# Cross-attention's scores from halves: three single-rate products in place of one fp32 product, and where the halves are made

## What was changed

The scores become three fp32r products of halves each (24 matmuls per head where 8 fp32 products stood). `qc` is replaced by `qc_h`, which ScalarE writes in the place of `qc` (scaled, type fp32r), and `qc_l`, which VectorE makes from the bank and `qc_h` in one scalar_tensor_tensor per chunk (`query_low`). The keys' halves are `kc_h` (one ScalarE copy of 128x2048, ahead of `vc_h`) and `kc_l` (one VectorE subtraction of 128x2048). TensorE now waits for `kc_l` before head 0's scores, where it waited for the transfer; and for the low halves of the queries, where it waited for ScalarE's copy. Three semaphores of an earlier part of the program are used again and get longer names.

```diff
 def head_scores(h):                                   # TensorE
     if h == 0:
-        pe.wait_ge(s["params_landed"], done.at("params_landed", 16 * (6 + 4 + 3)))
+        pe.wait_ge(s["decay_masked_or_keys_low"], done.at("decay_masked_or_keys_low", 1))
     else:
         pe.wait_ge(s["probs"], done.at("probs", NT * h))
-    pe.wait_ge(s["evacuated"], done.at("evacuated", 2 * h + 2))
+    pe.wait_ge(s["chunk_products_or_query_split"], done.at("chunk_products_or_query_split", 2 * h + 2))
     for t in range(NT):
+        tk = slice(t * P, t * P + P)
         for k in range(2):
-            mm(ps[:, t // 2, MEM * (t % 2):MEM * (t % 2) + MEM], qc[:, h % 2, k, t * P:t * P + P],
-               kc[:, 2 * h + k, :], k == 0, k == 1, "scores" if (t % 2 and k == 1) else None)
+            three_t(ps[:, t // 2, MEM * (t % 2):MEM * (t % 2) + MEM], qc_h[h % 2][:, k, tk],
+                    qc_l[h % 2][:, k, tk], kc_h[:, 2 * h + k, :], kc_l[:, 2 * h + k, :], k == 0, k == 1,
+                    "scores" if (t % 2 and k == 1) else None)
...
 for p in range(1, 4):                                 # TensorE, the pairs of the projection
     if p >= 2:
-        pe.wait_ge(s["evacuated"], done.at("evacuated", 2 * p))
+        pe.wait_ge(s["chunk_products_or_query_split"], done.at("chunk_products_or_query_split", 2 * p))
...
 def queries(h):                                       # ScalarE
     for c in range(2):
         product(2 * h + c)
-        act.activation(qc[:, h % 2, c, :], ps[:, (2 if h else 0) + c, :], ACT.Copy, scale=256 ** -0.5)\
-           .then_inc(s["evacuated"], 1)
+        act.activation(qc_h[h % 2][:, c, :], ps[:, (2 if h else 0) + c, :], ACT.Copy, scale=256 ** -0.5)\
+           .then_inc(s["cb_products_or_query_high"], 1)
...
 landed(6 + 4 + 3)
+act.activation(kc_h[:, :, :], kc[:, :, :], ACT.Copy).then_inc(s["decayed_or_keys_high"], 1)
 act.activation(vc_h[:, :, :], vc[:, :, :], ACT.Copy).then_inc(s["hi_ready"], 1)
...
+def query_low(h):                                     # VectorE
+    for c in range(2):
+        dve.wait_ge(s["cb_products_or_query_high"], done.at("cb_products_or_query_high", 2 * h + c + 1))
+        dve.scalar_tensor_tensor(qc_l[h % 2][:, c, :], ps[:, (2 if h else 0) + c, :], 256 ** -0.5,
+                                 qc_h[h % 2][:, c, :].bitcast(F32), ALU.mult, ALU.subtract)\
+           .then_inc(s["chunk_products_or_query_split"], 1)
+
+def first_low():
+    query_low(0)
+    dve.wait_ge(s["decayed_or_keys_high"], done.at("decayed_or_keys_high", 1))
+    dve.tensor_tensor(kc_l[:, :, :], kc[:, :, :], kc_h[:, :, :].bitcast(F32), ALU.subtract)\
+       .then_inc(s["decay_masked_or_keys_low"], 1)
+
-residual_gain()
+residual_gain(between=first_low)        # between the four multiplications and the four additions
...
 for h in range(X_HEADS):
     head_softmax(h)
     if h == 0:
         ...                                           # vc_l
     else:
         head_low(h - 1)
+    if h + 1 < X_HEADS:
+        query_low(h + 1)
     turned_low(h)
```

More of the change, by code:

```diff
@@ L105 @@
     "cumulated", "decay_in", "decays", "tokens_x",
-    "cb_products", "decay_masked", "decay_exp", "decayed",
-    "chunk_products", "state_ready",
+    "cb_products_or_query_high", "decay_masked_or_keys_low", "decay_exp", "decayed_or_keys_high",
+    "chunk_products_or_query_split", "state_ready",
     "gate_in", "gate_exp",
@@ L390, in build @@
     sc3 = place("sc3", [P, 2, NT, MEM], F32, 72)
+    qc_h = [place(f"qc_h{i}", [P, 2, T], F32R, at) for i, at in enumerate((24, 8))]
+    qc_l = [place(f"qc_l{i}", [P, 2, T], F32R, at) for i, at in enumerate((28, 12))]
+    kc_h = place("kc_h", [P, KD, MEM], F32R, (first_consts_at - arena) / KB)
+    kc_l = place("kc_l", [P, KD, MEM], F32R, 32)
     pt_h = place("pt_h", [P, 2, T], F32R, 80)
@@ L1124, in _ @@
                     if c >= 1:
-                        pe.wait_ge(s["decayed"], done.at("decayed", j - 1))
+                        pe.wait_ge(s["decayed_or_keys_high"], done.at("decayed_or_keys_high", j - 1))
                     mm(ps[:, g, 0:P], xc1[:, 4, tk], cz[:, g, tk])
@@ L1129, in _ @@
                         mm(ps[:, 2 + g, h * P:h * P + P], dt_a[:, col:col + 1].broadcast_to([P, P]), consts["tri"],
-                           inc="cb_products" if h == 3 else None)
+                           inc="cb_products_or_query_high" if h == 3 else None)
                 if c >= 1:
@@ L1140, in _ @@
                 for g in range(S_GROUPS):
-                    pe.wait_ge(s["decayed"], done.at("decayed", 2 * c + g + 1))
+                    pe.wait_ge(s["decayed_or_keys_high"], done.at("decayed_or_keys_high", 2 * c + g + 1))
                     for h in range(4):
@@ L1144, in _ @@
                         mm(ps[:, 4, q:q + HD], lm[:, g, h, :], xdt[:, c, q:q + HD],
-                           inc="chunk_products" if (h == 3 and g == 1) else None)
+                           inc="chunk_products_or_query_split" if (h == 3 and g == 1) else None)
             pe.wait_ge(kv_out, 8)
@@ L1554, in _ @@
                 rows_t(oh3, ol3, KD, ready=heads_for, late=(lambda: head_transposes(3), lambda: head_values(3)))
-                done.passed(evacuated=8, probs=NT * X_HEADS, divided=8, divided_too=8, probs_low=X_HEADS,
+                done.passed(decay_masked_or_keys_low=1, chunk_products_or_query_split=2 * X_HEADS, probs=NT * X_HEADS, divided=8, divided_too=8, probs_low=X_HEADS,
                             probs_t_copied=X_HEADS, lo_ready=1 + X_HEADS)
@@ L1824, in _ @@
                     kv_store(6)
-                act.wait_ge(s["decay_masked"], done.at("decay_masked", j + 1))
+                act.wait_ge(s["decay_masked_or_keys_low"], done.at("decay_masked_or_keys_low", j + 1))
                 for h in range(4):
@@ L2176, in _ @@
                 normalise_tiles(beside=(lambda: split(1)) if l < LAYERS - 1 else None, last=l == LAYERS - 1)
-                done.passed(products=2 * NT, evacuated=18 + 8 + 8, gain_used=3, gates_full=2 * pairs, hidden=2 * pairs,
+                done.passed(products=2 * NT, evacuated=18 + 8, gain_used=3, gates_full=2 * pairs, hidden=2 * pairs,
                             params_landed=16 * (6 + 4 + 3 + 4 + 4))
@@ L2374, in layer_norm, with residual_gain @@
                     done.passed(products=NT, last_half=1, half_summed=1, squared=1)
-            def residual_gain():
+            def residual_gain(between=None):
                 for t in range(NT):
@@ L2379, in residual_gain @@
                 link(ins)
+                if between is not None:
+                    between()
                 for t in range(NT):
@@ L2514, in _ @@
                                       ps[:, g, 0:P].unsqueeze(1).broadcast_to([P, 4, P]), ALU.mult)\
-                       .then_inc(s["decayed"], 1)
-                dve.wait_ge(s["chunk_products"], done.at("chunk_products", c + 1))
+                       .then_inc(s["decayed_or_keys_high"], 1)
+                dve.wait_ge(s["chunk_products_or_query_split"], done.at("chunk_products_or_query_split", c + 1))
                 for g in range(S_GROUPS):
@@ L2892, in _ @@
                         head_low(h - 1)
+                    if h + 1 < X_HEADS:
+                        query_low(h + 1)
                     turned_low(h)
                 head_low(X_HEADS - 1)
-                done.passed(scores=2 * X_HEADS, probs=NT * X_HEADS, sums_inverted=2 * X_HEADS, probs_t_copied=X_HEADS,
+                done.passed(decayed_or_keys_high=1, cb_products_or_query_high=2 * X_HEADS, scores=2 * X_HEADS, probs=NT * X_HEADS, sums_inverted=2 * X_HEADS, probs_t_copied=X_HEADS,
                             probs_t=X_HEADS, values=X_HEADS, hi_ready=1 + X_HEADS, products=8)
```

10 lines of the change are left out of this document (5 added, 5 removed).

## The program it belongs to

```
q = (u @ cq_w).reshape(B, S, 4, 256)              # S = 512 tokens, u is 512 x 1024
k, v = split(mem @ ckv_w, 2); k, v: (B, 256, 4, 256)   # 256 memory rows
s = einsum('bshd,bmhd->bhsm', q, k) * 256 ** -0.5  # scores: per head 512 x 256, over d = 256
p = softmax(s); o = einsum('bhsm,bmhd->bshd', p, v); return o @ co_w
```

## Baseline

| | us |
|---|---|
| median of 3 runs | 2540.39 |
| span of the profiled execution, first to last instruction | 2537.7 |
| between the two (the page gives no other time of the profiled execution) | 2.7 |
| TensorE busy (97% of the span) | 2473.7 |
| VectorE busy (49%) | 1249.2 |
| ScalarE busy (44%) | 1110.3 |
| GpSimd busy (35%) | 886.2 |

### Profiler output for the unedited kernel

How to read it: one execution, slowest core, us unless ns; L and a number is a source line. 1 busy time by engine, 2 the same in 40 slices (tenths; PEclk the granted TensorE clock), 3 DMA queues, 4 the chain that set the end, 5 groups by cost and what they waited for, 6 DMA issues and landing times.

```text
span 2537.7 us, 30048 instructions
## 1 busy us (share of the span) xinstructions
PE 2473.7 (97%) x12010; PEld 2019.3 (80%) x12010; DVE 1249.2 (49%) x1747; ACT 1110.3 (44%) x1706; POOL 886.2 (35%) x390
## 2 busy tenths in 40 slices
PE   8989999999999999999999999999999999999998
PEld 7778868888777888878788888777888878788886
DVE  2995468886586357372610111676466362510112
ACT  3344247775458374243422222466473253322222
POOL 4462110000232444432344344323444332444444
PEclk9999999999999999999999999999999999999999
DMA  6332359999321333332233233222333332233232
GB/s 221 92 88 72 109 188 394 394 383 333 99 67 51 98 93 100 116 108 75 77 98 125 92 93 99 76 59 67 100 95 97 108 108 75 92 94 122 83 100 83
DMA packets 220218, 318.76 MB, mean 126 GB/s; under 512 B 17200, under 2 KB 176048, under 8 KB 219952
## 3 DMA queue, kind: packets, MB, share of 16 engines
q1 hardware_dynamic: 202384, 286.34, 34.6%
q10 hardware_dynamic: 15536, 22.62, 2.6%
q0 software_dynamic: 2160, 7.89, 0.8%
HBM read 301.06 MB, written 15.75 MB: 125 GB/s over the span
## 4 chain that ended last, share of the span: by engine, by line
PE 84%; DVE 12%; ACT 2%; issue 1%; DMA 1%; POOL 0%; ACTq 0%; DVEq 0%; SPq 0%
PE ps L721 79%; PE ps L902 3%; PE ps L736 2%; DVE ix L2434 1%; DVE top L2432 1%; DVE stats L2301 1%; DVE ps L2220 1%; DVE rows L2378 1%; DVE x_lo L2214 1%; DVE pair_l L2611 1%; DVE rows L2381 0%; ACT sc L1977 0%; ACT pair_h L1853 0%; DVE sc L2776 0%; DVE nmax L2753 0%
## 5 line engine op out<-in xcount | busy, mean ns | idle before, releaser
L661 POOL TENSOR_TENSOR w_lo<-w_raw,w_hi 128x1024 fp32r<-128x1024 f32 x331 | 812.7, 2464 | 1316.4 <-ACT w_hi L1610 1316.3
L721 PE MATMUL ps<-x_hi,w_hi 128*128 128x512 f32 x1624 | 639.4, 394 | 14.1 <-DVE x_lo L2214 9.7
L721 PE MATMUL ps<-x_lo,w_hi 128*128 128x512 f32 x1624 | 633.0, 390 | 0.0
L721 PE MATMUL ps<-x_hi,w_lo 128*128 128x512 f32 x1624 | 632.7, 390 | 0.0
L1610 ACT ACTIVATE w_hi<-w_raw 128x1024 fp32r<-128x1024 f32 x331 | 342.4, 1053 | 457.5 <-PE ps L721 435.3
L721 PEld LDWEIGHTS ps<-x_hi,w_hi 128*128 128x128 f32 x1624 | 305.3, 188 | 85.0 <-issue 12.4
L721 PEld LDWEIGHTS ps<-x_lo,w_hi 128*128 128x128 f32 x1624 | 305.1, 188 | 64.4
L721 PEld LDWEIGHTS ps<-x_hi,w_lo 128*128 128x128 f32 x1624 | 305.5, 188 | 62.3 <-issue 0.5
L2911 DVE TENSOR_TENSOR fhd<-fsg,ps 128x512 f32<-128x512 f32 x44 | 30.1, 687 | 382.7 <-PE ps L721 382.7
L2611 DVE TENSOR_TENSOR pair_l<-pair_raw,pair_h 128x2048 fp32r<-128x2048 f32 x84 | 189.8, 2287 | 31.1 <-ACT pair_h L1853 31.1
L1853 ACT ACTIVATE pair_h<-pair_raw 128x2048 fp32r<-128x2048 f32 x84 | 157.9, 1911 | 2.8 <-ACT yb L1868 2.8
(11 more groups left out here) (434 smaller groups left out, 4197.2 us busy)
## 6 DMA issues: line engine op xcount, KB each, us to landing
w_raw<-in_w_in SPq DMA_DIRECT2D x102, 512.0 KB, 3.7
w_raw<-in_ffn_wi SPq DMA_DIRECT2D x88, 512.0 KB, 3.5
pair_raw<-in_w_gate SPq DMA_DIRECT2D x56, 512.0 KB, 6.2
pair_raw<-in_w_up SPq DMA_DIRECT2D x56, 512.0 KB, 7.9
pair_raw<-in_w_down SPq DMA_DIRECT2D x56, 512.0 KB, 7.1
w_raw<-in_ffn_wo SPq DMA_DIRECT2D x44, 512.0 KB, 3.5
w_raw<-in_w_out SPq DMA_DIRECT2D x24, 512.0 KB, 3.5
kv_raw<-in_ckv_w SPq DMA_DIRECT2D x20, 512.0 KB, 4.0
```

The source lines that it names most:

```text
L661: pool.tensor_tensor(w_lo[:, slot, :], w_raw[:, slot, :], w_hi[:, slot, :].bitcast(F32), ALU.subtract).then_inc(lo_done, 1)
L721: ins = pe.matmul(o, a, b, start=first, stop=last)
```

## Timing with the edit

About level: a run takes 0.47% more time than it did.

| | median of the runs, us | runs |
|---|---|---|
| before | 2540.76 (2539.54 to 2541.21) | 4 |
| changed | 2552.25 (2551.26 to 2553.57) | 4 |

The ratio is 1.0047, with an interval of 1.0033 to 1.0061: the change costs 11.5 us of the medians. Forecast were 2550.8 us and a range of 2546 to 2556. The profiled execution of the changed kernel is the longest of its four, 2553.57 us with a span of 2551.8, so 1.8 us lie around the span. If as much lies around the span of before, 2537.7, the profiled execution there is the shortest of its four, 2539.54, and not 2.7 but 1.8 lie around it too (an estimate from these two numbers). The two spans differ by 14.1 us, so not all of what the trace shows belongs to the medians.

What follows compares the result with a forecast made beforehand. TensorE was busy 97%, but VectorE paced the 20 us where the change works. Layer losses of 5.3 (6.2 + 1.2 - 2.1) and 5.1 (6.0 + 1.2 - 2.1) added 10.4 to 2540.4: 2550.8 us, range 2546 to 2556.

Steps and rivals of the forecast that it cites:

- The place and the mechanism: Each layer's cross-attention before pair 2 of the projection: VectorE sets the pace, so a microsecond added to its chain costs one.
- Pair 2's start: TensorE's start of projection pair 2, after head 1's low halves on VectorE: later by 6.2 us in layer 1, 6.0 in layer 2.
- The first wait: Before head 0's scores: TensorE waits for the keys' low half, starting 4.3 us late; this alone would cost little.
- One sign of being wrong: On TensorE before pair 2: the forecast is wrong if pair 2 follows pair 1 by less than 6 us in either layer.
- The other two signs: Wrong if score products pace above 0.15 us, or if VectorE's additions' total changes by a microsecond or more.
- The products: Score blocks on TensorE: 24 products at 0.115 us take 2.76 instead of 3.45; three heads save 2.1 us per layer.
- the sum of 10.4: Whole kernel: layer 1 loses 5.3 us and layer 2 5.1, from pair 2's delay, later heads and the products' saving.
- Later heads: Pair 3 about 0.65 us late and head 3's scores 0.55, both behind query low halves: +1.2 us per layer.
- The clock (1): TensorE's waits before head 0's scores and pair 2: clock falls, +3.7 us if paid once per layer, 2554.5 us; chance 20%.
- The additions that miss GpSimd's instruction (2): VectorE's residual additions, starting later, avoid colliding with GpSimd: 2.25 us less per layer, 2546.3 us; chance 8%.
- Loads that bind (3): Score products on TensorE pace 0.192 us by weight loads, 4.6 us per head: 2561.9 us; chance 4%.
- A gain (4): VectorE's new work fits into its waits, so all eight heads' product savings arrive, 5.5 us: 2534.9 us; chance 5%.

Runs made afterwards that it cites:

- Experiment 3: Changed kernel with head 0's scores behind both slabs of pair 1 instead of between them; 2556.25 us, ratio to before 1.0061.
- experiment 8: Changed kernel with 16 and 10 idle products put into TensorE's waits before head 0's scores and before pair 2; 2553.46 us, ratio to before 1.0046.
- experiment 1: Changed kernel with its halves and waits kept but plain fp32 score products, plus one short product per head; 2556.58 us, ratio to before 1.0062.
- experiment 2: Changed kernel without low halves, high halves in their place in the products, TensorE waiting only for high halves; 2539.74 us, ratio to before 0.9996.
- experiments 2 and 4: The latter: changed kernel with the residual bias's four additions moved behind head 0's last low half; 2550.22 us, ratio to before 1.0037. Experiment 2 has its own line.
- experiment 6: Changed kernel's products and halves in another order on TensorE, ScalarE and VectorE; 2533.18 us, ratio to before 0.9969.

## Review

### Why the prediction was right

**The place and the mechanism: right.** The whole loss lies in the two stretches, and it is the chain over VectorE to pair 2. Experiment 3 excludes the first wait as its cause, experiment 8 the clock as more than a small part, and experiment 1 shows that it is larger still without the products. With what the traces measured for its terms, layer 1's sum is 5.98 - 3 x 0.58 + 1.46 = 5.70 (it lost 5.67), and layer 2's, with the 1.5 of the clock, 6.21 - 1.74 + 1.46 + 1.5 = 7.43 (it lost 7.4). Nothing of the trace's loss is left over.

**Pair 2's start: right to a few tenths.** Forecast +6.2 and +6.0; the trace has +5.98 in layer 1, and in layer 2 2081.52 - 6.68 - 2068.63 = +6.21, where 2068.63 is pair 2's start before. In layer 2 the transfer landed a little later than I had taken it to, by ScalarE's timeline, 2063.82 - 6.68 - 2056.81 = 0.33:

```profile
2063.82 1.91 ACT L2138 ACTIVATE kc_h<-kc 128x2048 fp32r<-128x2048 f32 x1 [4.06 <-DMA vc<-kvs]
```

**The first wait: right,** 4.27 and 4.49 us for 4.3. That it costs nothing was right for this kernel only: in experiments 2 and 4, where VectorE's chain is shorter, TensorE's wait there is on the path. "This alone would cost little" held because something else was later, which the prediction said, and by little, which it did not: it had pair 1 end at about 1134 and TensorE wait some 2.7 us before pair 2, and in layer 1 pair 1 ended 2.6 later, at the slower clock, which left 1.34.

**One sign of being wrong came, and the sign was badly set.** Pair 2 was to follow pair 1 by 6 us or more in both layers. It started 1140.01 - 1137.63 = 2.4 us behind pair 1's end in layer 1 and 3.65 in layer 2. The prediction's own figures, 1134 and 1139.2, are only 5.2 apart, so this sign contradicted the forecast that it was to test. If the 6 us meant pair 2's delay against before, 5.98 and 6.21 stand at the edge of it. The other two signs did not come: the products pace 0.120, and the additions take 6.81 us for 6.85.

**The products: mis-sized by 4%.** 24 take 2.87 us, 0.120 each, where I took 0.115 from the kv_raw products: a saving of 0.58 per head instead of 0.69, or 1.7 per layer instead of 2.1. That makes 0.7 us in all, and with it the sum of 10.4 comes to 11.1. The Trainium skill's figure ("TensorE: Matmul & The Clock Gate", LDWEIGHTS), by which a load takes 0.107 us, would have given 2.6; the trace has 0.120 per product with its load.

**Later heads: right, and short by some 0.25 per layer.** From pair 2's start to pair 3's there are 1158.23 - 1140.01 = 18.22 us in layer 1, where there were 18.06, although head 1 saves 0.58 in between: 0.74 late. From there to head 3's scores there are 18.30 us for 18.16, 0.72 late. That is 1.46 in all, where I had 1.2, and the row of head 3's scores before is this:

```profile
1169.24 3.69 PE L721 MATMUL ps<-kc,qc 128*128 128x256 f32 x16
```

With these 0.5 us of both layers the sum comes to 11.6, against 11.5 of the medians.

**The rivals.** The clock (1): it fell in the first wait of both layers, hidden as said, and in one of two second waits, at 1.5 us where the prediction priced 1.85. As the main cause of the loss it falls by experiment 8. The additions that miss GpSimd's instruction (2): they take 6.81 us, 6.85 before, and one of them still 3.4. Loads that bind (3): 0.120, not 0.192. A gain (4): not in this order; experiment 6 shows the condition under which it comes, low halves that TensorE doesn't wait for, and the gain is then 3.7 us from the products.

**What stays open.** How often the clock falls in the second wait. The four runs of the changed kernel lie in two pairs, 2553.57 and 2553.14 at a mean granted clock of 0.993, 2551.26 and 2551.36 at 0.994, which would fit a fall in some executions only; but experiment 8's five runs, all at 0.996, lie 2.2 us apart as well.

### What to carry to other kernels

A faster form of an instruction has to be charged with the work that prepares its operands, on the engine that prepares them and in the order in which that engine's queue stands: here 0.58 us per head was saved on TensorE, at head 0 while it was waiting anyway, and 6 us per layer were put in front of a start that it waits for. When two chains meet at one start, a saving or a delay in one is worth nothing until it passes the other, so work out both; a look for the engine with the largest busy share would have found only TensorE, in both kernels. And a change that loses may only stand in the wrong order: the same products and halves, in another order on three engines, gained 0.3% instead of losing 0.5%. Over half of that gain, 4.6 of 8.25 us, comes with the order alone, so the order was worth a look before any product was made faster.

### What the runs showed of the hardware

- An fp32r product of 256 columns with its own 128-column weight load paces 0.120 us at 2.4 GHz, and at 1.2 GHz 0.22 (5.29 / 24, head 0's).
- The granted clock fell about a microsecond behind a wait as short as 1.89 us, with products on both sides of it (experiment 2), and it did not fall in or behind the changed kernel's wait of 1.34 before pair 2 in layer 1. In the wait of 2.61 there in layer 2 it fell.
- The collision of VectorE's additions with GpSimd is real and can be missed: in both layers of experiment 2, where GpSimd's split began only as the additions ended (at 1126.26 for 1126.55, at 2061.50 for 2061.60), the four took 4.63 us instead of 6.8, about four times 1.2. The second rival's mechanism exists, then, but not in the changed kernel. VectorE's timeline of experiment 2, layer 2:

```profile
2056.97 4.63 DVE L2390 TENSOR_TENSOR rows<-rows,gain 128x1024 f32<-128x1024 f32 x4
```
